# A two-norm boundary whose second sum comes from y squared and x times y

**Profile.** The page is one execution under the profiler, slowest core; times in us unless marked ns, Lnnn a source line. Parts: engine busy times, 40 slices in busy tenths (PEclk is TensorE's granted clock), DMA queues, the critical chain, the costliest instruction groups (busy, mean ns, idle before and its releaser), DMA issues.

```text
span 2138.9 us, 29934 instructions
## 1 busy us (share of the span) xinstructions
PE 2083.6 (97%) x11714; PEld 1746.6 (82%) x11714; DVE 1230.1 (58%) x1956; ACT 822.7 (38%) x1216; POOL 94.2 (4%) x80
## 2 busy tenths in 40 slices
PE   7999999999999999999999999999999999999998
PEld 5897888888878988888888888886677788888887
DVE  4667776666667346556333336526569756545455
ACT  3433353424244222335243343335445534324243
POOL 0000000000000014200000000000021000000000
PEclk8999999999999999999999999999999999999999
DMA  9452325666542432231322333222012231322321
GB/s 305 158 198 79 104 93 171 205 215 212 183 159 82 153 99 99 85 98 61 103 93 92 98 99 94 72 65 89 4 47 82 67 99 59 118 79 98 100 87 69
DMA packets 224631, 239.36 MB, mean 112 GB/s; under 512 B 6642, under 2 KB 219021, under 8 KB 223877
## 3 DMA queue, kind: packets, MB, share of 16 engines
q1 hardware_dynamic: 182757, 193.73, 28.2%
q10 hardware_dynamic: 41760, 44.06, 6.3%
HBM read 230.81 MB, written 6.31 MB: 111 GB/s over the span
## 4 chain that ended last, share of the span: by engine, by line
PE 85%; DVE 6%; ACT 3%; DMA 2%; DVEq 1%; issue 1%; SPq 1%; POOL 0%; POOLq 0%; ACTq 0%
PE bank L578 58%; PE bank L1237 4%; PE bank L745 3%; PE bank L715 3%; PE bank L828 2%; PE bank L1220 1%; PE bank L1209 1%; DMA ada_raw<-in_ada_w 1%; PE bank L1167 1%; PE bank L1197 1%; PE bank L1349 1%; DVE w_lo L1995 1%; PE bank L1288 1%; PE bank L1273 1%; ACT w_hi L1422 1%
## 5 line engine op out<-in xcount | busy, mean ns | idle before, releaser
L1995 DVE TENSOR_TENSOR w_lo<-raw,w_hi 128x2048 fp32r<-128x2048 f32 x137 | 313.9, 2292 | 219.5 <-ACT w_hi L1422 219.2
L578 PE MATMUL bank<-h_hi,w_hi 128*128 128x512 f32 x1040 | 406.2, 391 | 0.0
L578 PE MATMUL bank<-h_hi,w_lo 128*128 128x512 f32 x1040 | 404.7, 389 | 0.0
L578 PE MATMUL bank<-h_lo,w_hi 128*128 128x512 f32 x1040 | 404.7, 389 | 0.0
L1422 ACT ACTIVATE w_hi<-raw 128x2048 fp32r<-128x2048 f32 x147 | 280.3, 1907 | 286.9 <-PE bank L578 274.8
L578 PE MATMUL bank<-g_hi,w_hi 128*128 128x512 f32 x604 | 235.9, 391 | 0.9 <-DVE w_lo L1995 0.9
L578 PE MATMUL bank<-g_hi,w_lo 128*128 128x512 f32 x604 | 235.0, 389 | 0.0
L578 PE MATMUL bank<-g_lo,w_hi 128*128 128x512 f32 x604 | 235.0, 389 | 0.0
L578 PEld LDWEIGHTS bank<-h_hi,w_hi 128*128 128x128 f32 x1040 | 195.2, 188 | 41.6 <-issue 1.5
L578 PEld LDWEIGHTS bank<-h_hi,w_lo 128*128 128x128 f32 x1040 | 195.2, 188 | 40.6
L578 PEld LDWEIGHTS bank<-h_lo,w_hi 128*128 128x128 f32 x1040 | 195.3, 188 | 40.4 <-issue 0.2
(11 more groups left out here) (477 smaller groups left out, 3886.6 us busy)
## 6 DMA issues: line engine op xcount, KB each, us to landing
raw<-in_ffn_w SPq DMA_DIRECT2D x64, 1024.0 KB, 5.3
ada_raw<-in_ada_w ACTq DMA_DIRECT2D x40, 1024.0 KB, 5.1
raw<-in_w_up SPq DMA_DIRECT2D x22, 1024.0 KB, 5.1
raw<-in_b_w_in SPq DMA_DIRECT2D x16, 1024.0 KB, 5.4
raw<-in_w_in SPq DMA_DIRECT2D x15, 1024.0 KB, 5.6
raw<-in_a_w_in SPq DMA_DIRECT2D x12, 1024.0 KB, 6.5
ada_head<-in_ada_w SPq DMA_DIRECT2D x8, 1024.0 KB, 11.9
raw<-in_b_w_out SPq DMA_DIRECT2D x8, 1024.0 KB, 5.2
```

Source lines behind the costliest of these rows:

```text
L578: mm = pe.matmul(o, x, y, start=(k == 0 and j == 0), stop=(k == kc - 1 and j == 2))
L1995: dve.tensor_tensor(w_lo[s][:], raw[s][:], f32(w_hi[s][:]), ALU.subtract).then_inc(sem("split_done"), 1)
```

**Old kernel.**

| quantity | value |
|---|---|
| device time, median of 3 runs | 2146.52 us (2141.67 to 2147.21) |
| profiled execution, span | 2138.9 us |
| PE busy | 2083.6 us (97%) |
| DVE busy | 1230.1 us (58%) |
| ACT busy | 822.7 us (38%) |
| POOL busy | 94.2 us (4%) |
| granted TensorE clock | 0.9 or more in all 40 slices but the first (0.8) |
| chain that ended last | PE 85%, DVE 6%, ACT 3%, DMA 2% |
| POOL TENSOR_TENSOR 128x512 (line 2929), mean | 1523 ns |
| POOL power 128x2 (line 2902), mean | 808 ns |
| DVE addition of two blocks to x, 128x512 (line 2108), first boundary, mean | 692 ns |
| ACT rounding of h, 128x256 (line 1489), first boundary, mean | 501 ns |
| PE column sums of y squared (line 654), first boundary, two groups | 1.2 and 1.1 us busy |

**Task.**

```python
def rmsnorm(x, g):
    return x * rsqrt(mean(x * x, axis=-1) + EPS) * g
...
x = x + g1 * rmsnorm(y, norm_g[i, 1])
h = rmsnorm(x, norm_g[i, 2]) * (1.0 + sc2) + sh2
y = jnp.square(jax.nn.relu(h @ ffn_w1[i])) @ ffn_w2[i]
x = x + g2 * rmsnorm(y, norm_g[i, 3])
```

**Patch.** The sum of squares of the new x is built from three sums: that of the old x (kept in `x_sum`), that of g squared times y squared, and that of g times x times y. `stat_pair` makes the sums over features with matmuls whose weights are columns of ones, g squared (both on the squares of y) and g (on the products x·y); `stat_turn` turns the rows back to tokens with a selecting matrix of three columns. The first four blocks are summed over all 512 tokens at the start of the last pair, the other four by halves. POOL makes the products x·y (VectorE the last of each half) and adds three of the four pairs of blocks to x. ScalarE's squares of x and VectorE's sums of squares go away. Both diagonals of a half are made, and both spreads done, before x is updated (`y_part`, `x_add`), and h follows pair by pair. The cut diff (left out: constants and small buffers, `sel`, `x_sum` set from the first norm, the renaming of semaphores, and the calls of `stat_columns` beside `y_block`, which no longer sums squares):

```diff
         w_hi2 = at("w_hi_third", "U", [P, TILE], F32R)
         w_lo2 = at("w_lo_third", "U", [P, TILE], F32R, 8192)
         ada_raw = at("ada_raw", "AD", [P, KB, 256])
-        xsq = at("x_squares", "AD", [P, KB, HALF])
+        xy_late = at("xy_late", "AD", [P, KB, HALF])
+        xy_early = at("xy_early", "H", [P, 4, S], F32, 16384 + 2 * 2048)
+        tab = [at(f"stat_cols{i}", "H", [P, 4, 64], F32, 16384 + (6 + i) * 2048 + 1024) for i in range(2)]
 
         next_w = {}
         for name in BOUNDS:
...
         sqa = at("sq_sum", "S2", [P, S])
         diag = at("diag", "S2", [P, S], F32, 2048)
+        diag_x = at("diag_x", "C", [P, S])
...
+            def stat_pair(o, b, squares, products, first, last):
+
+                for j in range(2):
+                    r = 64 * j
+                    pe.matmul(o[r:r + 32], stat_cols(b + j)[:, 0:32], squares[j], start=first, stop=last, skip_group_check=True)
+                    mm = pe.matmul(o[r + 32:r + 64], stat_cols(b + j)[:, 32:64], products[j], start=first, stop=last,
+                                   skip_group_check=True)
+                mm.then_inc(sem("stat_used"), 1)
+
+            def early_stats(name, i):
+
+                kb_ = BOUNDS[name]
+                pe.wait_ge(sem("y_squared"), 12 * kb_ + 2 * i + 2)
+                pe.wait_ge(sem("xy_pool"), 10 * kb_ + 2 * i + 2)
+                stat_pair(bank[7], 2 * i, [T[2 * i + j][:] for j in range(2)], [xy_early[:, 2 * i + j] for j in range(2)],
+                          i == 0, i == 1)
+
+            def late_stats(name, half, i):
+
+                kb_, hs = BOUNDS[name], slice(half * HALF, half * HALF + HALF)
+                pe.wait_ge(sem("y_squared"), 12 * kb_ + 4 + 4 * half + 2 * i + 2)
+                pe.wait_ge(sem("xy_pool"), 10 * kb_ + 4 + 3 * half + (3 if i else 2))
+                if i:
+                    pe.wait_ge(sem("xy_dve"), 2 * kb_ + half + 1)
+                stat_pair(bank[5 if half else 7][:, 0:HALF], 4 + 2 * i, [T[2 * i + j][:, hs] for j in range(2)],
+                          [xy_late[:, 4 * half + 2 * i + j] for j in range(2)], half == 1 and i == 0, i == 1)
+
+            def stat_turn(name, half):
+
+                o = bank[norm_banks(name, half)[0]]
+                pe.wait_ge(sem(f"sq_ready{half}"), BOUNDS[name] + 1)
+                parts = [rows_y[:, HALF:S], rows_y[:, 0:HALF]] if half else [rows_y[:, 0:HALF]]
                 for c in range(2):
-                    mm = pe.matmul(o[:, c:c + 1], xsq[:, 0, c * P:c * P + P], ones[:, 0:1], start=True, stop=True)
+                    for i, rows in enumerate(parts):
+                        mm = pe.matmul(o[:, 3 * c:3 * c + 3], rows[:, c * P:c * P + P], sel[:], start=(i == 0),
+                                       stop=(i == len(parts) - 1), skip_group_check=True)
                 mm.then_inc(sem(f"sq_used{half}"), 1)
 
             def spread_half(name, half, second=False):
                 pe.wait_ge(sem(f"diag_ready{half}"), 2 * BOUNDS[name] + second + 1)
-                pe.matmul(bank[norm_banks(name, half)[3 if second else 1]][:, 0:HALF], ones[:], diag[:, half * HALF:half * HALF + HALF],
+                dg, o = diag_x if second else diag, bank[norm_banks(name, half)[1]]
+                pe.matmul(o[:, second * HALF:second * HALF + HALF], ones[:], dg[:, half * HALF:half * HALF + HALF],
                           start=True, stop=True).then_inc(sem(f"rs_ready{half}"), 1)
 
             def last_pair(name, t, q, hi, lo, before_second=None):
@@ -698,18 +732,26 @@
                         if name == "ffn0" and (half, m) == (1, 1):
                             pe.wait_ge(sem("ada_added"), 2)
                         for k in range(KB):
-                            if (half, m, k) == (1, 0, 3):
+                            if not two and (half, m, k) == (1, 0, 3):
...
+                            if not two and (half, m, k) == (1, 0, 7):
+                                spread_half(name, 0)
+                            if two and (half, m, k) == (0, 0, 2):
+                                early_stats(name, 0)
+                            if two and (half, m, k) == (0, 1, 4):
+                                early_stats(name, 1)
+                            if two and (half, m, k) == (0, 3, 2):
+                                late_stats(name, 0, 0)
+                            if two and (half, m, k) == (1, 0, 4):
+                                late_stats(name, 0, 1)
+                            if two and (half, m, k) == (1, 1, 1):
+                                stat_turn(name, 0)
+                            if two and (half, m, k) == (1, 2, 0):
                                 spread_half(name, 0)
                             if two and (half, m, k) == (1, 2, 2):
-                                x_rows(name, 0, True)
-                            if two and (half, m, k) == (1, 3, 0):
-                                x_rows(name, 0, False)
-                            if two and (half, m, k) == (1, 3, 2):
-                                x_turn(name, 0)
-                            if two and (half, m, k) == (1, 3, 6):
                                 spread_half(name, 0, True)
+                            if two and (half, m, k) == (1, 3, 1):
+                                late_stats(name, 1, 0)
                             ab = [(wh[:, k, bs], hi[:, k, hs]), (wh[:, k, bs], lo[:, k, hs]), (wl[:, k, bs], hi[:, k, hs])]
...
             def norm_step(name, k):
 
                 if k == 1:
-                    sums(name, 1)
+                    late_stats(name, 1, 1)
                 if k == 2:
+                    stat_turn(name, 1)
+                if k == 5:
                     spread_half(name, 1)
+
+            def norm_amid(name, k):
+
                 if k == 5:
-                    x_rows(name, 1, True)
-                if k == 6:
-                    x_rows(name, 1, False)
-
-            def norm_amid(name, k):
-
-                if k == 6:
-                    x_turn(name, 1)
-                if k == 7:
                     spread_half(name, 1, True)
 
             def first_pair(name, t, q):
...
-                def x_squares(half, i):
-                    act.wait_ge(sem(f"x_ready{half}"), 4 * kb_ + i + 1)
-                    if half and i == 0:
-                        act.wait_ge(sem("sq_used0"), 2 * kb_ + 2)
-                    act.activation(xsq[:, 2 * i:2 * i + 2], X[:, 2 * i:2 * i + 2, hs[half]], ACT.Square)\
...
+                def stat_rows(half):
+                    act.wait_ge(sem("stat_used"), 6 * kb_ + 4 + 2 * half)
+                    if half:
+                        act.wait_ge(sem("sq_used0"), kb_ + 1)
+                        i = act.activation(rows_y[:, 0:HALF], bank[5][:, 0:HALF], ACT.Copy)
+                    else:
+                        i = act.activation(rows_y[:], bank[7][:], ACT.Copy)
+                    i.then_inc(sem(f"sq_ready{half}"), 1)
+
+                def late_square(half, m):
+                    if two and half == 0 and m % 2 == 0:
+                        act.wait_ge(sem("stat_used"), 6 * kb_ + m // 2 + 1)
+                    y_square(m, y[m], hs[half])
+
+                def split_next(s, piece=None):
 
...
-                for m in range(3):
-                    y_square(m, y[m], hs[0])
+                for m in range(4):
+                    late_square(0, m)
                     if name == "ffn0" and m == 0:
                         ada_row_copy(11, 44)
-                split_next(1)
-                y_square(3, y[3], hs[0])
+                split_next(1, 0)
                 if two:
-                    for i in range(4):
-                        x_squares(0, i)
-                    y_square(0, y[0], hs[1])
-                    x_row(0)
-                    y_square(1, y[1], hs[1])
+                    stat_rows(0)
+                split_next(1, 1)
+                if two:
+                    late_square(1, 0)
+                    late_square(1, 1)
                     w_split(u + 1, 0, 4 * q + 2)
-                    y_square(2, y[2], hs[1])
                     hi(0, range(2))
-                    y_square(3, y[3], hs[1])
-                    hi(0, range(2, 5))
-                    x_squares(1, 0)
-                    x_squares(1, 1)
-                    hi(0, (5,))
-                    x_squares(1, 2)
-                    x_squares(1, 3)
-                    hi(0, (6,))
-                    x_row(1)
-                    hi(0, (7,))
+                    late_square(1, 2)
+                    hi(0, range(2, 4))
+                    late_square(1, 3)
+                    stat_rows(1)
+                    hi(0, range(4, KB))
                     w_split(u + 1, 1, 4 * q + 4)
                     hi(1, range(KB))
...
+                def xy_last(half):
+
+                    dve.tensor_tensor(xy_late[:, 4 * half + 3], X[:, KB - 1, hs[half]], y[3][:, hs[half]], ALU.mult)\
+                       .then_inc(sem("xy_dve"), 1)
+
```

(226 more changed lines are left out.)

123 lines of the change are left out of this document (42 added, 81 removed).

**Effect.** Change in run time: +1.2%.

| | before | after |
|---|---|---|
| device time, median | 2146.86 us (4 runs, 2141.67 to 2148.93) | 2168.76 us (4 runs, 2167.47 to 2175.72) |
| ratio, 95% interval | | 1.0116 [1.0098, 1.0135] |
| profiled execution, span | 2138.9 us | 2167.5 us |
| TensorE, mean granted clock | 0.994 | 0.989 |
| VectorE's h_lo, 48 with a shift / 32 without, mean | 483 / 422 ns | 846 / 623 ns |

The kernel became 22 us slower by the medians, 21 to 29 us by the ratio's interval. The profiled executions differ by 28.6 us; of that 4.6 us lie ahead of the first boundary, where the change does not act.

A forecast was written before the change was run, and what follows sets the result against it. TensorE was taken to set the pace. Per boundary, 1.5 us more work, 1.2 to 3 more waiting, about 1 of new waits and 2 saved gave about 2 us, 8 in all: 2154 us, range 2137 to 2170.

The forecast's parts named there:

- New waits at the boundary: At each boundary's closely placed spreads: about 1 us of new waits.
- TensorE's clock at its upper level throughout: Not stated in the prediction: its sum per boundary has work and waits in us, and no term for a lower clock.
- Each later pair also waits for POOL's addition: Second half of each boundary: POOL's addition takes about 1.5 us beside 0.97 us of VectorE work, up to 2 us more.
- the forecast 1.2 to 3: Second half of each boundary, where VectorE feeds TensorE: 1.2 to 3 us more waiting.
- The operations that the prediction adds up to 12.4 us: Second half, spread to last block: three VectorE operations a block and one paired addition, against 9.0 us of TensorE's work.
- VectorE is spared some 4 us a boundary.: VectorE has some 4 us less work a boundary, so the second half's norm can start earlier.
- 1.5 us more work a boundary for the sums.: TensorE's rows, column sums and turns at each boundary: 7.9 us after, estimated as 1.5 us more.
- 2 us saved: TensorE's waits for squares of x and of y, with smaller ones, can go: about 2 us a boundary.
- The sum: Per boundary: 1.5 us more work, 1.2 to 3 more waiting, about 1 new waits, 2 saved: about 2 us.
- The other side: TensorE's added work falls into its waits, second half comes forward: nearly 14 us go, 6 come, 2138 us; faster 0.28.

**Why the prediction was right in direction and far too low in size.**

The prediction forecast 2154 us, 8 us slower than before, with a range of 2137 to 2170 us. Measured were 2168.8 us, 22 us slower, which lies in the range only by its last 1.2 us. The main cause is the order of VectorE's queue in the first pair after each boundary: TensorE waited there for x times y of the last block (11.7 us in four waits), and its clock fell to half afterwards. Moving that product ahead of one `y_part` (g times y times the norm's factor) and one pair of low parts of h (h_lo) in VectorE's queue, and nothing else, brought 2168.8 down to 2153.5 us. The second cause, which also makes the product later, is POOL's addition to x beside VectorE's h_lo: with the additions moved beside another operation, and the product at its place in the queue, the kernel took 2152.1 us, and with both moves 2141.0 us, 0.2% less than before the change.

- **New waits at the boundary: "about 1 us of new waits at the closely placed spreads", and no other.** This is the step that failed. The waits for diagonals came as forecast: 4.3 us at the four boundaries, 0.3 before, 1.0 more each. But the large new wait is another one, which the sum left at nothing: the sum over the last two blocks, put second in the first pair's queue, waits nearly 3 us each time for a product that VectorE makes only behind a y_part and two low parts of h, slowed ones. The prediction listed POOL's and VectorE's work but never followed VectorE's queue to that product.
- **TensorE's clock at its upper level throughout.** The sum priced every wait at its own length. In the first pairs the granted clock fell from 1.00 to means of 0.87 to 0.95, some 27 us at half speed in all; the same matmuls kept TensorE busy for 120.7 us, and for 109.9 us when the product came early. 80 useless matmuls placed in the wait made the kernel 9.4 us faster. No term of the sum stood for this, 2.7 us a boundary.
- **"Each later pair also waits for POOL's addition", up to 2 us more a boundary.** The size was near, the mechanism wrong. VectorE waited for none of the additions; it lost about 1 us beside each, because its h_lo slows while POOL adds. With the additions on VectorE, h_lo went back from 846 to 481 ns, but VectorE had to make them, and the time stayed at 2169.1 us. TensorE's waits for h_lo rose by 7.7 us in all, 1.9 a boundary, inside the forecast 1.2 to 3. (The operations that the prediction adds up to 12.4 us, eight blocks at 476, 476 and 485 ns and one addition of 692 ns, come to 12.2.)
- **"VectorE is spared some 4 us a boundary."** Not what came out: over the last and first pairs together it is busy for 200.2 us in place of 193.1. 24.0 us of this are h_lo's slowing beside POOL, 6.0 a boundary, more than the six additions of 693 ns that POOL took over; without it VectorE would have been spared 4.2 us a boundary. The term was right and the slowing stood at nothing. And more of its work now falls in the first pairs, where TensorE stands for it: 121.6 us in place of 102.6, against 78.7 in place of 90.5 in the last pairs.
- **"1.5 us more work a boundary for the sums."** Too high. Rows, column sums and turns took 26.5 us in four boundaries before (13.4 + 9.1 + 4.0; the 9.1 are 11.3 less out2's 2.2) and 27.6 after (11.0 + 8.5 + 8.1), a part of it at half clock. With the product early, where no first pair's mean clock was below 1.00, they took 24.4 (10.1 + 8.5 + 5.8), 0.5 us a boundary less than before. The 512-wide early groups took 1.06 us each, not 1.6.
- **"2 us saved" from the old waits.** Right: those for the squares of x (5.7 us) and of y (1.3 us) are gone, 1.8 a boundary.
- **The sum.** By its own terms it comes to 1.7 to 3.5 us a boundary; it took "about 2". As measured, its terms are 0.5 less work, 1.9 and 1.0 of waits and 1.8 saved: 0.6 us a boundary. The two that it lacked, 2.9 for the product and 2.7 for the clock, make it 6.2, 25 us in all, where the profile's boundaries grew by 23.5. So the right direction was luck in good part: it comes from costs that were left out more than from those given.
- **The other side.** It gave 2138 us, by nearly all waits gone and the second half brought forward. With both moves of the order the new scheme took 2141.0 us, near that number but not in that way: TensorE still waited 12.4 us for h_lo, 4.3 for diagonals and 2.3 for the product, 19.0 us where the kernel before waited 15.6 in all for h_lo, squares and diagonals. It was busy for less: over last and first pairs 225.2 us in place of 230.4, some 3 us of it, by an estimate from their means, because the two last pairs at a mean clock of 0.95 now stood at 1.00; what the rest is was not tested. The order that came with the scheme cost 28 us.

POOL's 256-wide products in the last pairs seem to slow VectorE too: the second diagonal of the first half, beside one, took 0.96 us in place of 0.42. This was not tested by itself.

**What to carry to other kernels.**

When sums or products move between engines, follow the in-order queue of the engine that makes the last input, entry by entry, to the place where the bottleneck engine's in-order queue stands for it: a product two entries too late cost 15.3 us here, while TensorE's arithmetic for the sums changed by 1 to 2 us. Price such a wait twice where TensorE is the bottleneck, once for its length and once for the clock that it may take down. Before giving work to POOL, see which VectorE operations will run beside it, and let those be the ones that read PSUM.

**What the runs showed of the hardware.**

- VectorE's SCALAR_TENSOR_TENSOR (128x256) with two tensors in SBUF took 0.88 us for two in a row alone and 1.90 us for two beside a POOL addition; with one tensor in PSUM two took 0.86 to 0.88 us either way. POOL's addition of 512 columns took 1420 to 1449 ns on average beside the first kind and 1286 ns beside the second.
- In the changed kernel the granted clock fell from 1.00 to 0.50 during or within 2 us of each of the four idle times of 2.8 to 3.0 us. The length of the one wait did not settle it: with the additions on VectorE the clock fell at two of four waits of 2.5 to 2.8 us, and with the additions beside the scaling of h at one of four of 1.7 to 1.9 us. In the kernel before it fell in two of the last pairs, once behind a wait of 2.2 us and once with none above 1.0 us. With the wait filled by useless matmuls no first pair's mean was below 1.00, though TensorE still waited 16 us for h_lo in them. Each of these is one profiled execution.
- Four matmuls into four strips of 32 output partitions, with different weights in each, ran together: eight records starting within 0.3 us, 0.63 us for a group of 256 columns and 1.06 us for 512, at full clock.
